# The first expert's rows selected on TensorE from SBUF, with the slot tables behind its first gate matmuls

**Profile.** The page is one execution under the profiler, slowest core; times in us unless marked ns, Lnnn a source line. Parts: engine busy times, 40 slices in busy tenths (PEclk is TensorE's granted clock), DMA queues, the critical chain, the costliest instruction groups (busy, mean ns, idle before and its releaser), DMA issues.

```text
span 1770.1 us, 22501 instructions
## 1 busy us (share of the span) xinstructions
PE 1717.7 (97%) x7815; PEld 1270.8 (72%) x7815; DVE 1530.7 (86%) x1274; ACT 1060.7 (60%) x814; POOL 184.5 (10%) x181
## 2 busy tenths in 40 slices
PE   7999989999988999999999999999999999999977
PEld 6888878878865777777777777777777777777646
DVE  4999998957466999999999999999999999999875
ACT  5222222255265777777777777777777777777544
POOL 1000000000010111211111111111111111111100
PEclk9999999999999999999999999999999999999969
DMA  5333322223477999999999999999999999999551
GB/s 178 96 95 97 98 79 69 75 71 96 146 287 265 367 375 367 364 366 376 364 374 369 371 360 379 371 366 369 370 372 365 366 372 365 377 355 373 187 235 48
DMA packets 110726, 485.63 MB, mean 274 GB/s; under 512 B 11496, under 2 KB 20672, under 8 KB 77344
## 3 DMA queue, kind: packets, MB, share of 16 engines
q1 hardware_dynamic: 102240, 464.88, 70.5%
q0 software_dynamic: 8320, 20.23, 3.6%
q10 hardware_dynamic: 128, 0.03, 0.0%
HBM read 477.10 MB, written 16.78 MB: 279 GB/s over the span
## 4 chain that ended last, share of the span: by engine, by line
PE 94%; DVE 3%; ACT 1%; DMA 1%; issue 1%; ACTq 0%; DVEq 0%; SPq 0%
PE banks L812 35%; PE banks L546 22%; PE banks L832 20%; PE banks L817 5%; PE banks L916 2%; PE banks L804 2%; PE banks L737 1%; PE banks L786 1%; PE banks L795 1%; DVE cv L1422 1%; PE banks L891 1%; PE banks L748 0%; PE banks L670 0%; PE banks L704 0%; PE banks L629 0%
## 5 line engine op out<-in xcount | busy, mean ns | idle before, releaser
L1725 DVE TENSOR_TENSOR lo<-wslot,hi 128x2048 fp32r<-128x2048 f32 x253 | 567.8, 2284 | 31.0 <-ACT hi L1130 31.0
L1130 ACT CAST hi<-wslot 128x2048 fp32r<-128x2048 f32 x252 | 481.9, 1913 | 167.0 <-PE banks L812 114.9
L1730 DVE TENSOR_TENSOR lo<-wslot,hi 128x2048 fp32r<-128x2048 f32 x128 | 292.9, 2290 | 46.4 <-ACT hi L1139 46.4
L1139 ACT CAST hi<-wslot 128x2048 fp32r<-128x2048 f32 x128 | 244.9, 1915 | 110.3 <-PE banks L812 79.2
L812 PE MATMUL banks<-hi,xT_hi 128*96 128x512 f32 x896 | 243.8, 394 | 2.3 <-DVE lo L1725 2.3
L812 PE MATMUL banks<-lo,xT_hi 128*96 128x512 f32 x896 | 243.7, 393 | 0.0
L812 PE MATMUL banks<-hi,xT_lo 128*96 128x512 f32 x896 | 243.4, 393 | 0.0
L962 ACT CAST whi<-raw 128x1024 fp32r<-128x1024 f32 x80 | 83.9, 1053 | 259.9 <-DMA raw<-in_w_in 199.8
L812 PEld LDWEIGHTS banks<-hi,xT_hi 128*96 128x96 f32 x896 | 144.9, 162 | 65.2 <-DVE lo L1725 2.8
L812 PEld LDWEIGHTS banks<-lo,xT_hi 128*96 128x96 f32 x896 | 145.1, 162 | 62.5
L812 PEld LDWEIGHTS banks<-hi,xT_lo 128*96 128x96 f32 x896 | 144.9, 162 | 62.4
(11 more groups left out here) (264 smaller groups left out, 2363.7 us busy)
## 6 DMA issues: line engine op xcount, KB each, us to landing
wslot<-in_w_gu SPq DMA_DIRECT2D x256, 1024.0 KB, 6.9
wslot<-in_w_down SPq DMA_DIRECT2D x128, 1024.0 KB, 7.6
raw<-in_w_in SPq DMA_DIRECT2D x40, 512.0 KB, 3.8
raw<-in_w_in SPq DMA_DIRECT2D x32, 256.0 KB, 3.1
yb<-y_rows SPq DMA_DIRECT2D x4, 2048.0 KB, 10.5
raw<-in_w_ret_out SPq DMA_DIRECT2D x8, 512.0 KB, 3.7
raw<-in_w_conv_out SPq DMA_DIRECT2D x8, 512.0 KB, 3.8
raw<-in_w_o SPq DMA_DIRECT2D x8, 512.0 KB, 3.7
```

Of the source, the lines that this page charges most:

```text
L1130: nc.scalar.copy(hi[s % 4][:], wslot[s][:]).then_inc(gu_hi, 1)
L1139: nc.scalar.copy(hi[r][:], wslot[GU_SLOTS + r][:]).then_inc(dn_hi, 1)
L1725: V.tensor_tensor(lo[s][:], wslot[s][:], hi[s % 4][:].bitcast(F32), ALU.subtract).then_inc(gu_lo, 1)
L1730: V.tensor_tensor(lo[GU_SLOTS + r][:], wslot[GU_SLOTS + r][:], hi[r][:].bitcast(F32), ALU.subtract).then_inc(dn_lo, 1)
```

**Timings so far.**

- median of 3 runs: 1770.82 us (1769.42 to 1772.29)
- the profiled execution: 1771.86 us, of it the span of the trace 1770.1 us
- busy in the span: PE, DVE, ACT, POOL: 97%, 86%, 60%, 10%
- chain that ended last, by engine: PE 94%, DVE 3%, ACT 1%, DMA 1%, issue 1%
- end of the output projection, first gate matmul, first slot of expert 1: 504.5, 533.7 and 568.6 us from the start of the span

**Reference program.**

```python
def moe(h, w_router, b_router, w_gu, b_gu, w_down, b_down):
    ...
    logits = (hf @ w_router + b_router).astype(jnp.float32)
    top_logit, top_idx = lax.top_k(logits, TOP_K)          # 4 of 32
    top_w = jax.nn.softmax(top_logit, axis=-1)
    ...
    xb = hf[buf_tok].reshape(n_blocks, MOE_BLOCK, d)       # rows sorted by expert
    def expert_block(args):
        xe, e = args
        gu = xe @ w_gu[e] + b_gu[e]
        gate, up = gu[:, :D_FF], gu[:, D_FF:]
        gate = jnp.minimum(gate, SWIGLU_LIMIT)
        up = jnp.clip(up, -SWIGLU_LIMIT, SWIGLU_LIMIT)
        act = (up + 1.0) * gate * jax.nn.sigmoid(SWIGLU_ALPHA * gate)
        return act @ w_down[e] + b_down[e]
    ...
x = x + moe(rms_norm(x, g_ffn[i]), ...)
gate = jax.nn.sigmoid(rms_norm(x, g_ple[i]) @ w_ple_gate[i])
x = x + gate * (p[i] @ w_ple_proj[i])
```

**Change tried.** Expert 0's rows are no longer gathered. The four normed row tiles each get a buffer and stay in SBUF. `place_first` makes, per token tile, a 128 by 96 matrix `spot` with a one where a token that chose expert 0 has its place; `select_first` multiplies the normed rows with it, so that banks 4 and 5 collect expert 0's rows, turned, over four token tiles. The splits of these rows read banks 4 and 5. The first two rank steps follow directly behind the output projection, each in its own columns of a bank (`counted`). `choose`'s followers change: `take_counts` keeps only the products, one reduction for all four tiles comes later. The transposes of `p` move behind the counts into banks 6 and 7; one embed tile (bank 6) stands ahead of expert 0's gate, seven behind it. The slot tables are multiplied inside expert 0's gate, after slot 1, into bank 7, and `places`, `read_tables` and the softmax `weights` stand between VectorE's weight splits for expert 0. The exponents move on ScalarE behind the first split of rows and `first_hi(2)`. ScalarE makes two high parts of expert 1 ahead of expert 0's sigmoid, VectorE their low parts ahead of `activate(0)`. GpSimd stores the rows without a turn of buffers, makes `sel`, and zeroes `xg` only after the select; SyncE waits for the select before it loads expert 0's down slots.

```diff
-        xn2 = [at(f"xn2_{i}", M + 145 + 4 * i, [P, D]) for i in range(2)]
+        xn2 = [at(f"xn2_{i}", M + kb, [P, D]) for i, kb in enumerate([145, 149, 113, 129])]
+        spot = at("spot", M + 126, [P, TT, CAP])
...
+        def counted(tt):
+            b, first = ((2, 0), (2, NE), (3, 0), (0, NE))[tt]
+            return bank[b][:, first:first + NE]
+
+        def embed_bank(i):
+            return bank[6] if i == 0 else bank[4 + i % 2]
...
             sp.wait_ge(lg_done, TT)
+            sp.wait_ge(xt_done, 1)
...
+            def select_first(tt):
+                pe.wait_ge(xn_ready, TT + tt + 1)
+                pe.wait_ge(spot_ready, tt + 1)
+                if tt == 0:
+                    pe.wait_ge(f_copied, 6)
+                for ct in range(CT):
+                    mm = nc.tensor.matmul(bank[4 + ct // 4][:, (ct % 4) * CAP:(ct % 4 + 1) * CAP],
+                                          xn2[tt][:, ct * P:(ct + 1) * P], spot[:, tt, :],
+                                          start=(tt == 0 and ct % 4 == 0), stop=(tt == TT - 1 and ct % 4 == 3))
+                if tt == TT - 1:
+                    mm.then_inc(xt_done, 1)
...
+                elif n == 6:
+                    ranks(0)
+                    ranks(1)
...
             logits(2)
-            pe.wait_ge(gf_in, 32)
-            for kt in range(2):
-                for tt in range(TT):
-                    tr = nc.tensor.transpose(bank[4 + kt][:, tt * P:(tt + 1) * P], p_in[:, tt, kt * P:(kt + 1) * P],
-                                             ident[:])
-            tr.then_inc(pT_done, 1)
             turn_tile_f(3)
-            ranks(0)
-            ranks(1)
+            select_first(0)
+            logits(3)
             ranks(2)
-            logits(3)
-            pe.wait_ge(pT_ready, 1)
-            pe.wait_ge(tail_in, 16)
-            embed(range(0, 2))
+            select_first(1)
             ranks(3)
             for j in range(TT):
                 mm = nc.tensor.matmul(bank[1][:, 0:NE], ones_b[:], msk_b[:, j, :],
                                       start=(j == 0), stop=(j == TT - 1))
             mm.then_inc(count_done, 1)
+            pe.wait_ge(gf_in, 32)
+            for kt in range(2):
+                for tt in range(TT):
+                    tr = nc.tensor.transpose(bank[6 + kt][:, tt * P:(tt + 1) * P], p_in[:, tt, kt * P:(kt + 1) * P],
+                                             ident[:])
+            tr.then_inc(pT_done, 1)
+            select_first(2)
+            select_first(3)
+            pe.wait_ge(pT_ready, 1)
+            pe.wait_ge(tail_in, 16)
+            embed(range(0, 1))
...
+                    if first and s == 1:
+                        tables(0, bank[7])
...
+                gate_up(n0, c0, first)
+                if first:
+                    pe.wait_ge(pp_ready, 1)
                 turn_x(c0 + 1, None)
                 if first:
-                    embed(range(6, 2 * TT))
+                    embed(range(1, 2 * TT))
                     pe.wait_ge(pp_ready, 2 * TT)
...
-            tables(0, first=True)
-            embed(range(2, 6))
-            turn_x(0, None)
             pe.wait_ge(bgu_ready, 1)
             pe.wait_ge(bgu_zero, 1)
+            pe.wait_ge(rank_used, TT)
+            pe.wait_ge(maxc_ready, 1)
             one_pass(0, 0, True)
...
             take_f(2)
             square_row(3)
-            act.wait_ge(pT_done, 1)
-            for kt in range(2):
-                ins = nc.scalar.copy(p_T[:, kt, :], bank[4 + kt][:])
-            ins.then_inc(pT_ready, 1)
             take_f(3)
-            embedded(range(0, 2))
-            first_hi(2)
             act.wait_ge(bank_done, 4 * CHUNKS)
             nc.scalar.activation(b_gu[2 * NE:P, :], ones[2 * NE:P, 0:1].to_broadcast([P - 2 * NE, 2 * FF]), ACT.Copy,
                                  scale=0.0).then_inc(bgu_zero, 1)
-            act.wait_ge(lg_ready, 1)
-            for tt in range(TT):
-                nc.scalar.activation(wtop[:, tt, :], top[:, tt, 0:TOPK], ACT.Exp,
-                                     bias=nmax[:, tt:tt + 1]).then_inc(exp_ready, 1)
-            embedded(range(2, 4))
             act.wait_ge(braw_in, 32)
             nc.scalar.copy(b_gu[0:NE, :], b_raw[0:NE, :])
             nc.scalar.copy(b_hi[NE:2 * NE, :], b_raw[NE:2 * NE, :]).then_inc(bhi_ready, 1)
-            embedded(range(4, 6))
+            act.wait_ge(pT_done, 1)
+            for kt in range(2):
+                ins = nc.scalar.copy(p_T[:, kt, :], bank[6 + kt][:])
+            ins.then_inc(pT_ready, 1)
+
+            def exponents():
+                act.wait_ge(lg_ready, 1)
+                for tt in range(TT):
+                    nc.scalar.activation(wtop[:, tt, :], top[:, tt, 0:TOPK], ACT.Exp,
+                                         bias=nmax[:, tt:tt + 1]).then_inc(exp_ready, 1)
...
+                x_T_hi(c0, 4 if first else 6)
                 if first:
+                    embedded(range(0, 1))
+                    first_hi(2)
+                    exponents()
                     act.wait_ge(bgu_ready, 1)
                     first_hi(3)
...
+                    gate_up_hi(n0 + 1, range(2), second=True)
+                    sigmoid(n0)
+                    x_T_hi(c0 + 1)
+                    embedded(range(1, 3))
+                    gate_up_hi(n0 + 1, range(2, 3), second=True)
+                    embedded(range(3, 5))
+                    gate_up_hi(n0 + 1, range(3, 4), second=True)
+                    embedded(range(5, 2 * TT))
...
-            for tt in range(TT - 1):
+            for tt in range(TT):
                 pool.wait_ge(xn_ready, TT + tt + 1)
-                pool.dma_start(hf_t[tt], xn2[tt % 2][:]).then_inc(hf_out[tt % 2], 16)
-            pool.wait_ge(bank_done, 4 * CHUNKS)
-            nc.gpsimd.memset(xg[:], 0.0).then_inc(xg_zero, 1)
-            pool.wait_ge(xn_ready, 2 * TT)
-            pool.dma_start(hf_t[TT - 1], xn2[(TT - 1) % 2][:]).then_inc(hf_out[(TT - 1) % 2], 16)
-            pool.wait_ge(xg_zero, 1)
+                pool.dma_start(hf_t[tt], xn2[tt][:]).then_inc(hf_out[tt % 2], 16)
+            pool.wait_ge(sel_col_ready, 1)
+            nc.gpsimd.tensor_copy(sel[:], sel_col[:, 0:1].to_broadcast([P, CAP])).then_inc(sel_ready, 1)
             for i in range(2):
                 pool.wait_ge(hf_out[i], 16 * TT // 2)
+            pool.wait_ge(xt_done, 1)
+            nc.gpsimd.memset(xg[:], 0.0).then_inc(xg_zero, 1)
+            pool.wait_ge(xg_zero, 1)
...
+            def place_first(tt):
+                dve.wait_ge(rank_done, max(tt + 1, 2))
+                dve.wait_ge(msk_count, tt + 1)
+                V.scalar_tensor_tensor(spot[:, tt, :], iota_cap, counted(tt)[:, 0:1],
+                                       msk_b[:, tt, 0:1].to_broadcast([P, CAP]),
+                                       ALU.is_equal, ALU.mult).then_inc(spot_ready, 1)
...
             invert(2)
+            place_first(0)
+            place_first(1)
             choose(2)
             normed_row(2)
-            rank_of(0)
-            rank_of(1)
-            rank_of(2)
+            take_counts(0)
+            take_counts(1)
             invert(3)
+            place_first(2)
             choose(3)
             normed_row(3)
-            numbers(2, TT)
-            places(0, TT - 1).then_inc(msk_ready, 1)
-            rank_of(3)
-            places(TT - 1, TT).then_inc(oh_ready, 1)
-            V.tensor_scalar(nmax, top[:, :, 0], -1.0, None, ALU.mult).then_inc(lg_ready, 1)
+            place_first(3)
+            take_counts(2)
+            take_counts(3)
             V.tensor_tensor(sel_col[:], ident[:, 0:NE], ident[:, NE:2 * NE], ALU.add).then_inc(sel_col_ready, 1)
             dve.wait_ge(count_done, 1)
             V.tensor_reduce(maxc[:], bank[1][0:1, 0:NE], AX_X, ALU.max).then_inc(maxc_ready, 1)
-
-            def read_tables(m, chain):
+            dve.wait_ge(bhi_ready, 1)
+            V.tensor_tensor(b_gu[NE:2 * NE, :], b_raw[NE:2 * NE, :], b_hi[NE:2 * NE, :].bitcast(F32),
+                            ALU.subtract).then_inc(bgu_ready, 1)
+            V.tensor_scalar(nmax, top[:, :, 0], -1.0, None, ALU.mult).then_inc(lg_ready, 1)
+            numbers(2, TT)
+            dve.wait_ge(rank_used, TT)
+            own.link(V.tensor_reduce(rank, prod[:], AX_X, ALU.add))
...
+                if first:
+                    x_T_lo(c0, 4)
+                    first_lo(1)
+                    places(0, TT).then_inc(oh_ready, 1)
+                    first_lo(2)
+                    gate_up_lo(n0, range(3, 4))
+                    read_tables(0, own, bank[7])
+                    gate_up_lo(n0, range(4, 5))
+                    weights()
+                    gate_up_lo(n0, range(5, GU_SLOTS))
+                    gate_up_lo(n0 + 1, range(2))
+                    for i in range(2):
+                        dve.wait_ge(hf_out[i], 16 * TT // 2)
+                    activate(n0, None)
```

(72 more changed lines are left out.)

54 lines of the change are left out of this document (18 added, 36 removed).

**Forecast.** Bound by when TensorE's gapless expert loop gets going: gate 0 ends 14.2 earlier (12.9 start, 2.55 clock, less 1.2), the gap grows from 9.1 to 16.0; 7.3 earlier, 1770.8 - 7.3 = 1763.5 us, range 1760.5 to 1768.

**Outcome.** Run time went down by 0.54%.

The changed kernel takes 1761.58 us (median; 1760.69 to 1762.21), the kernel before 1770.4 (1769.42 to 1772.29): a ratio of 0.9946, 95% interval 0.9936 to 0.9956. The forecast was 1763.5, its range 1760.5 to 1768. The gain is 8.8 us where 7.3 were forecast. The changed kernel's profiled execution took 1761.58 (span 1759.8).

The account below looks back on a forecast made before the run.

Parts of the forecast that it names:

- What bounds the kernel: Expert loop: TensorE busy 40.00 of 40 us, so whatever happens before the loop moves its end one for one.
- finish line: Start of expert 1's first slot, 568.64 before; forecast 561.3, 7.3 us earlier.
- The selection costs 0.11 an instruction and is hidden: Ahead of gate 0: 16 instructions a tile, 1.75 us, four tiles 7.0, in TensorE's idle time; cover 1.0.
- Rival (c): Selection instructions dearer than 0.11: gain gone at 0.24 each, 1785 at the 512-column price; chance 0.05.
- The start at 520.8, held by the biases and VectorE: First gate matmul 12.9 earlier than before; VectorE reaches the rows at 519.7, a microsecond after they are there.
- Rival (b): Rows come early but something else, such as late biases, holds gate 0 or 1: 1767 to 1773; chance 0.09.
- The clock is up in gate 0: Expert 0's gate: clock 1.00 between 521 and 545 after 1.35 of standstill, worth 2.55 against before.
- Rival (a): Clock low in gate 0 again: price 2.55, giving 1766.1, up to 1.5 more if low in selects; chance 0.18.
- Gate 0 at 24.5: Expert 0's gate: 23.3 for bias and eight slots, 0.9 for the tables, 0.3 wait at slot 5.
- The gap at 16.0: Between gate 0 and expert 1's first slot: seven embed tiles at 1.81 each, 15.7 plus small ScalarE delays; 9.1 before.
- The sum: 545.3 + 16.0 = 561.3 at the finish line; 56.8 from R, the first rank step or logits matmul behind the output projection.
- Moved waits: SyncE's new wait for the selects moves loads little; GpSimd's gather lands at 539, wanted at 545.3, cover 6.

Follow-up runs that it names:

- e2: Changed kernel with every select matmul issued twice, so expert 0's rows come out doubled; 1769.37 us.
- e4: Changed kernel with embed tile 0 moved from ahead of gate 0 into the gap, so all eight tiles stand there; 1765.62 us.
- e3: Changed kernel with VectorE's weight split of slot 1 put ahead of the rows' split, for a longer TensorE standstill; 1768.17 us.
- e5: Changed kernel with VectorE's negation, numbers and reduction moved ahead of the subtraction of the biases, into its wait there; 1761.48 us.
- e1: Kernel before with embed tiles 2 to 5 moved from ahead of gate 0 into the gap behind it; 1777.67 us.
- e9: Changed kernel with VectorE's work moved as in e5, TensorE's last-embed-copy wait dropped, slot 2 cast ahead of embed tile 0's copy; 1760.97 us.
- e6: Changed kernel with TensorE's wait for the last embed copy moved behind the turn of the activations; 1760.89 us.
- e7: Changed kernel with the edits of e5 and e6 together; 1760.21 us, ratio 0.9948 against the kernel before.

**Why the prediction was right, and where it was not.**

- **What bounds the kernel.** The loop took 1087.2 in both kernels; the time followed the finish line. Shown by the two traces, and by e2 to e4: each one's later finish is found in its span, together with the part behind the loop (e3: 4.75 at the finish, 0.57 of a later R and 1.18 behind the loop make up the 6.5 of its span).
- **The selection costs 0.11 an instruction and is hidden.** 1.76 a tile against 1.75 forecast, seen again doubled in e2. Rival (c) fell; e2 also gives the cover, 0.94 where 1.0 was said.
- **The start at 520.8, held by the biases and VectorE.** 520.64. The parts are as forecast: landing 7.04, two copies to 515.7, the subtraction to 518.0, the split from 519.54 (forecast 519.7). e5 moved it by moving VectorE's work, e2 found the next thing behind it. Rival (b) did not come: the biases' landing of 7.04 stayed within the 7.2 that the sum allowed.
- **The clock is up in gate 0.** It is, after 1.25 of standstill; e3 and e4 show the loss when TensorE stands longer. Rival (a) was a real danger: e3 pays 2.5 for it.
- **Gate 0 at 24.5.** It took 24.09. The tables measured 0.71, not 0.9, and slot 5's wait is within 0.1, not 0.3.
- **The gap at 16.0: the step that was mis-sized.** It took 15.18. The prediction priced an embed tile at 1.81, half of the two-tile row's 3.62, and a group's duration includes the tail of its last matmul. In a block the seven took 12.06 in the chain, 1.72 each, as e1 and e4 also show. The tiles and the last copy together took 12.88 (545.39 to 558.27) where 13.4 were said. And the 0.3 of delays by ScalarE did not come: its copies came out in time for every tile. 0.5 + 0.3 is the 0.8 that the gap was short.
- **The sum.** 55.62 from R against 56.8: 1.2 of larger gain, of which 0.8 are the gap and 0.4 gate 0. What is left of 8.8 in medians against 8.55 at the finish is within what the part behind the loop varies. For the profiled execution 1764.6 was forecast and 1761.58 measured: 1.25 of these 3.0 are the finish, 0.3 an earlier R and the loop, and 1.5 the part behind the loop. The prediction put that part at no difference, and nothing in the profiles makes the 1.5 a merit of the change.
- **Moved waits.** SyncE's loads of expert 1 came earlier and held nothing. GpSimd's gather was issued at 532.71 and its rows were wanted at 544.73; TensorE did not wait there.

**What to carry to other kernels.**

A dearer instruction can win where it takes a long chain of small steps and a transfer off the way: price it against the time in which its engine stands idle, and then look what comes last in its place (here the biases, a microsecond later). Work that leaves an idle place for a busy one costs its whole duration there, so count each tile of it. Price a repeated tile from start to start within a long group and not from the busy time of a short one, which has the last matmul's tail in it.

**What was not expected of the hardware.**

The clock's fall is not decided by the length of a standstill alone, for those seen here between 1.9 and 2.4 us. After 2.32 of waiting at the end of the gap it stayed at 1.00 before, and fell to 0.50 in e1. Behind the loop both kernels stand still for 1.88. TensorE by stretch, the kernel before and then the changed kernel:

```profile
1668.90:1675.90 7.00, 4.53 (x19) 1.00 0.98 345
```

```profile
1660.07:1667.07 7.00, 5.54 (x17) 0.76 0.99 349
```

The same code came out at 1.00 in one and at 0.76 in the other. Later, in the last projection, TensorE waits for VectorE ahead of a turn of `x`. TensorE's timeline, the kernel before, the changed kernel and e9:

```profile
1716.69 1.53 PE L900 MATMUL banks<-ident,x 128*128 128x128 f32 x8 [2.40 <-DVE x L1816]
```

```profile
1708.09 1.09 PE L927 MATMUL banks<-ident,x 128*128 128x128 f32 x8 [1.76 <-DVE x L1871]
```

```profile
1706.54 1.11 PE L926 MATMUL banks<-ident,x 128*128 128x128 f32 x8 [2.19 <-DVE x L1870]
```

From this turn to the next it took 13.45, 11.83 and 13.44. In the kernel before, e1 to e4 and e9 the standstill was 2.19 to 2.41 and the clock fell to 0.50 behind it; in the changed kernel (both profiles), e5, e6 and e7 it was 1.10 to 1.76 and the clock stayed at 1.00. These 1.6 are nearly all of what the part behind the loop varies by. Kernels with the change stand on both sides, so the change alone does not settle it; how often either comes is open.

At the start of gate 0 the clock was up after 1.25 in both profiles of the changed kernel, and low after 3.06, 3.48, 4.55 and 5.42. One fall stands apart. In the kernel before, the clock is at 1.00 up to 512 and then at 0.57, after a standstill of only 1.42 and the logits behind it. What decides in these cases was not tried.
